# Attention of a streaming encoder step: one key/value group on each half of the partitions, scores on 64x64 tiles and values on 64-column tiles of TensorE

## The diff under test

The queries stay where normalisation leaves them (`qraw`); the columns of the query and gate weights and the rows of the output weights are permuted on the host, so that heads of key/value group 0 lie on partitions 0 to 63 and those of group 1 on 64 to 127. Scores of a chunk are eight 64x64-tile matmuls of 192 columns, values are matmuls into 64 output partitions of 256 columns each, and keys and values are kept once. The query gain moves from the key copy into the scaling of the queries. The five scheduled lists (DMA, ScalarE, VectorE, GpSimd, TensorE) are reordered, among them the loads, and the ring of earlier rows has 6 places in place of 8. The reordered lists are left out below.

```diff
-XR_RING = 8
+XR_RING = 6
-        vd = sb("vd", [P, 4, KVH, 2, HD])
+        vd = sb("vd", [P, 4, KVH, HD])
-        qbd = sb("qbd", [P, PAIRS, CHUNKS, 2, CHUNK])
-        kTd = sb("kTd", [P, KVH, KEYS + BAND])
-        kfd = sb("kfd", [P, 10, 2, HD])
+        kTa = sb("kTa", [P, KEYS + BAND])
...
             def load_frames(t):
-                if t == XR_RING // 2:
+                if t == 4:
                     sp.wait_ge(set_rows, 1)
                 if t >= XR_RING:
                     sp.wait_ge(st_psum, (t - XR_RING) // BATCH + 1)
...
-            def q_heads(n):
-                act.wait_ge(qn_ready, n + 1)
-                act.wait_ge(set_own, 3)
+            def sample_queries():
+
+                act.wait_ge(qn_ready, PAIRS)
+                act.wait_ge(set_own, 2)
                 for e in range(2):
                     rows = slice(e * HD, (e + 1) * HD)
-                    act.activation(qbd[rows, n, :, e, :], qraw[rows, n, 0:OWN].rearrange("p (c q) -> p c q", q=CHUNK), ACT.Copy)
-                    last = act.activation(qbs[rows, n, e, :], qraw[rows, n, OWN:Q], ACT.Copy)
+                    last = act.activation(qbs[rows, e, :, :], qraw[rows, :, OWN:Q], ACT.Copy)
...
             def q_scale(n):
                 dve.wait_ge(q_rinv, n + 1)
-                dve.tensor_tensor(qraw[:, n, :], qraw[:, n, :], qsv[:, n % 2, :], ALU.mult).then_inc(qn_ready, 1)
+                dve.wait_ge(next_in, 16)
+                dve.scalar_tensor_tensor(qraw[:, n, :], qraw[:, n, :], qgain, qsv[:, n % 2, :], ALU.mult,
+                                         ALU.mult).then_inc(qn_ready, 1)
-            def double_k():
-                ...
-                for e in range(2):
-                    dve.tensor_tensor(kfd[:, 8:10, e, :], heads(cache_k), qgain.unsqueeze(1).to_broadcast([P, 2, HD]),
-                                      ALU.mult)
-                    last = dve.tensor_tensor(kfd[:, 0:8, e, :], heads(flat(kraw[:, :, :])),
-                                             qgain.unsqueeze(1).to_broadcast([P, 8, HD]), ALU.mult)
...
             def y_attention(c):
-                for e in range(2):
-                    rows = slice(e * HD, (e + 1) * HD)
-                    src = T[2][rows, 0:wide].rearrange("p (n e q) -> p n e q", n=PAIRS, e=2)[:, :, e, :]
-                    dve.scalar_tensor_tensor(gate[rows, 0:4, cols], src, 0.5, gate[rows, 0:4, cols], ALU.mult,
-                                             ALU.mult).then_inc(ya_ready, 1)
+                dve.scalar_tensor_tensor(gate[:, 0:4, cols], T[2][:, 0:wide].rearrange("p (n q) -> p n q", n=PAIRS), 0.5,
+                                         gate[:, 0:4, cols], ALU.mult, ALU.mult).then_inc(ya_ready, 1)
...
             def keys_T(g):
-                for t, k in enumerate((g, 2 + g, 4 + g, 8 + g)):
-                    last = pe.transpose(bank[:, t * P:(t + 1) * P], kfd[:, k, :, :].rearrange("p e d -> p (e d)"), ident)
+                for t, keys in enumerate((kraw[:, 0, :], kraw[:, 1, :], kraw[:, 2, :], cache_k)):
+                    last = pe.transpose(bank[:, t * P:(t + 1) * P], keys, ident)
...
             def scores(c):
-                for n in range(PAIRS):
-                    last = pe.matmul(S[n // 2][:, n % 2 * BAND:(n % 2 + 1) * BAND],
-                                     qbd[:, n, c, :, :].rearrange("p e q -> p (e q)"),
-                                     kTd[:, n // 2, c * CHUNK:c * CHUNK + BAND], start=True, stop=True)
-                    if n % 2:
-                        last.then_inc(s_psum, 1)
+                for i in range(2):
+                    for g, half in ((0, 0), (1, 1), (0, 1), (1, 0)):
+                        rows, at = slice(g * HD, (g + 1) * HD), slice(half * CHUNK, (half + 1) * CHUNK)
+                        last = pe.matmul(S[g][at, i * BAND:(i + 1) * BAND], qraw[rows, 2 * i + half, c * CHUNK:(c + 1) * CHUNK],
+                                         kTa[rows, c * CHUNK:c * CHUNK + BAND], start=True, stop=True)
+                last.then_inc(s_psum, 1)
...
             def weigh_values(c):
-                for g in range(KVH):
-                    cols = slice(g * wide, (g + 1) * wide)
-                    first = v_first[:, g, :, :].rearrange("p e d -> p (e d)")
-                    second = v_second[rows, g, :, :].rearrange("p e d -> p (e d)")
-                    pe.matmul(T[2][:, cols], first, pTa[:, cols], start=True, stop=False)
-                    last = pe.matmul(T[2][:, cols], second, pTb[rows, cols], start=False, stop=True)
+                for v, p, keys in ((v_first, pTa, slice(0, P)), (v_second, pTb, rows)):
+                    for g in range(KVH):
+                        last = pe.matmul(T[2][g * HD:(g + 1) * HD, 0:wide], v[keys, g, :], p[keys, g * wide:(g + 1) * wide],
+                                         start=(p is pTa), stop=(p is pTb))
                 last.then_inc(pv_psum, 1)
```

More of the change, by code:

```diff
@@ L83 @@
 BATCHES = PRE // BATCH
[L84 to L87, removed]
+USES = [(u[:-1], int(u[-1])) if u[:3] not in ("pre", "out") else (u[:3], int(u[3:])) for u in ("akv0 akv1 akv2 akv3 gq0 pre0 pre1 pre2 pre3 gk0 gv0 gv1 pre4 gv2 pre5 pre6 pre7 pre8 pre9 aq0 aq1 "
+              "aq2 qs0 aq3 qs1 pre10 pre11 pre12 pre13 qs2 qs3 gate0 kT0 cT0 cT1 kS0 gate1 gate2 gate3 cnT0 cnT1 "
+              "gate4 gate5 gate6 as0 as1 as2 keT0 gate7 su0 su1 go0 go1 go2 pw0 pw1 oT0 oT1 out0 out1 out2 out3 "
+              "out4 out5 out6 out7").split()]
 USE = {u: n for n, u in enumerate(USES)}
@@ L213, in build @@
         on = sb("on", [P, 3, GH * GV])
+        sce = sb("sce", [P, PAIRS, 2 * P])
+        sco = sb("sco", [P, PAIRS, 2 * P])
+        sus = sb("sus", [P, 3, GH * GV])
+        cn = sb("cn", [P, 3, CD])
+        rpad = sb("rpad", [P, XR_RING * (D + 2) - (16 * PAIRS + 2 * 512 + 3 * GH * GV * 2 + 4 * PAIRS * P + 3 * CD)])
         el = ExitStack()
@@ L466, in _ @@
             load_window(1)
-            load_weights(0, range(1, 2))
+            load_weights(0, range(1, 3))
             load_window(2)
-            load_weights(0, range(2, 5))
+            load_weights(0, range(3, 4))
             load_window(3)
             load_window(4)
+            load_weights(0, range(4, 6))
             load_window(5)
-            load_weights(0, range(5, 7))
             load_window(6)
+            load_weights(0, range(6, 8))
+            load_weights(1, range(0, 2))
+            load_weights(1, range(3, 4))
+            load_weights(1, range(2, 3))
             load_window(7)
-            load_weights(0, range(7, 8))
-            load_weights(1, range(0, 5))
+            load_weights(1, range(4, 5))
             load_constants(N_FIRST, N_NEXT, next_in)
-            load_tile(0)
-            load_weights(1, range(5, 8))
-            load_tile(1)
+            load_weights(1, range(5, 6))
+            load_key_weights(0)
+            load_weights(1, range(6, 7))
+            load_key_weights(1)
+            load_weights(1, range(7, 8))
             load_weights(2, range(1, 2))
             load_weights(2, range(0, 1))
-            load_key_weights(0)
-            load_weights(2, range(3, 4))
[L486 to L490, removed]
+            load_frames(0)
+            load_weights(2, range(2, 3))
+            load_tile(0)
+            load_weights(2, range(4, 5))
+            load_frames(1)
+            load_weights(2, range(3, 4))
+            load_tile(1)
             load_tile(2)
@@ L497, in _ @@
             load_frames(3)
+            load_frames(4)
+            load_frames(5)
+            load_weights(3, range(3, 4))
+            load_tile(4)
             load_weights(3, range(0, 1))
-            load_tile(4)
-            load_frames(4)
+            load_weights(3, range(4, 5))
+            load_weights(3, range(1, 2))
+            load_tile(5)
             load_weights(3, range(2, 3))
-            load_tile(5)
-            load_weights(3, range(3, 4))
             load_tile(6)
-            load_weights(3, range(1, 2))
-            load_frames(5)
             load_tile(7)
             load_tile(8)
+            load_tile(9)
             load_frames(6)
@@ L511, in _ @@
             load_frames(8)
[L512 to L516, removed]
-            load_frames(9)
+            load_weights(3, range(5, 8))
+            load_frames(9)
+            load_tile(10)
+            load_tile(11)
+            load_weights(4, range(0, 1))
+            load_weights(4, range(3, 4))
+            load_tile(12)
+            load_weights(4, range(2, 3))
@@ L518, in _ @@
+            load_tile(13)
+            load_weights(4, range(1, 2))
+            load_weights(4, range(4, 5))
             load_frames(10)
             load_frames(11)
[L520 to L526, removed]
             load_frames(12)
             load_frames(13)
+            load_weights(4, range(5, 7))
@@ L538, in _ @@
             load_weights(6, range(0, 1))
-            load_weights(6, range(2, 3))
+            store_cache()
+            load_weights(6, range(1, 4))
```

(284 more changed lines are left out.)

277 lines of the change are left out of this document (110 added, 167 removed).

## The computation

```python
q = rmsnorm(aq.reshape(B, L, 8, 64), q_g)
k = rmsnorm(ak.reshape(B, L, 2, 64), k_g)
v = av.reshape(B, L, 2, 64)
k_all, v_all = concatenate([k_hist, k]), concatenate([v_hist, v])
# chunks of 64 frames; each sees a band of 192 keys
s = einsum('bnqhgd,bnkhd->bnhgqk', qb, kb) * 64 ** -0.5 - slopes * dist
m = max(max(s), sink)
p = exp(s - m)
w = p / (sum(p) + exp(sink - m))
o = einsum('bnhgqk,bnkhd->bnqhgd', w, vb)
y_attn = o * silu(ag)
y = concatenate([y_attn, y_gla, y_conv]) @ w_out
```

## Baseline

| | before |
|---|---|
| median of 3 runs | 221.22 us |
| the profiled execution's own time | 219.92 us |
| its span on the slowest core | 217.8 us |
| TensorE (PE) busy | 207.5 us, 95% |
| VectorE (DVE) busy | 160.3 us, 74% |
| ScalarE (ACT) busy | 121.7 us, 56% |
| GpSimd (POOL) busy | 30.2 us, 14% |

### Profiler output for the unedited kernel

How to read it: one execution, slowest core, us unless ns; L and a number is a source line. 1 busy time by engine, 2 the same in 40 slices (tenths; PEclk the granted TensorE clock), 3 DMA queues, 4 the chain that set the end, 5 groups by cost and what they waited for, 6 DMA issues and landing times.

```text
span 217.8 us, 3978 instructions; the slowest of 8 cores (215.3 to 217.8 us)
## 1 busy us (share of the span) xinstructions
PE 207.5 (95%) x1407; PEld 185.1 (85%) x1407; DVE 160.3 (74%) x404; ACT 121.7 (56%) x281; POOL 30.2 (14%) x49
## 2 busy tenths in 40 slices
PE   8399999999999999999999999799999998999995
PEld 8399999999998499996965749689998876799994
DVE  0287966488548986768988789998979999985311
ACT  2578734667637448429866308879986745342000
POOL 3000003101011690001150004600000005000000
PEclk9969999999999999999999999999999999999999
DMA  5999699699996299990985200026523064068831
GB/s 100 251 286 310 202 237 298 199 242 297 331 359 222 75 289 349 235 321 38 247 291 168 67 30 3 0 55 190 147 94 99 2 141 112 0 155 141 183 80 50
DMA packets 19139, 37.54 MB, mean 172 GB/s; under 512 B 3504, under 2 KB 9008, under 8 KB 18992
## 3 DMA queue, kind: packets, MB, share of 16 engines
q1 hardware_dynamic: 19120, 37.30, 60.0%
HBM read 35.82 MB, written 1.47 MB: 171 GB/s over the span
## 4 chain that ended last, share of the span: by engine, by line
PE 68%; DVE 19%; DMA 6%; issue 3%; SPq 1%; ACT 0%; POOL 0%; DVEq 0%
PE J L1690 14%; PE J L1736 13%; PE S L1779 11%; PE T L1713 6%; PE J L1702 5%; PE J L2021 4%; PE J L1724 4%; DMA xres<-window 3%; DMA first_raw<-w_conv 3%; DVE wl L1066 3%; PE S L1713 2%; DVE wl L1064 2%; PE T L1757 1%; PE S L2021 1%; PE S L1964 1%
## 5 line engine op out<-in xcount | busy, mean ns | idle before, releaser
L1690 PE MATMUL J<-xh,wh 128*128 128x264 f32 (+1 forms) x112 | 33.4, 298 | 0.0
L1690 PE MATMUL J<-xl,wh 128*128 128x264 f32 (+1 forms) x112 | 32.3, 289 | 0.0
L1690 PE MATMUL J<-xh,wl 128*128 128x264 f32 (+1 forms) x112 | 32.3, 288 | 0.0
L671 ACT ACTIVATE wh<-wraw,const 128x512 fp32r<-128x512 f32 (+2 forms) x40 | 25.3, 672 | 8.3 <-PE J L1690 4.3
L1736 PE MATMUL J<-wk,xp 128*128 128x144 f32 x224 | 29.3, 286 | 0.0
L1736 PEld LDWEIGHTS J<-wk,xp 128*128 128x128 f32 x224 | 28.4, 190 | 0.7 <-issue 0.5
L1064 DVE SCALAR_TENSOR_TENSOR wl<-wraw,const,wh 128x512 fp32r<-128x512 f32 (+2 forms) x40 | 26.3, 695 | 1.5 <-ACT wh L671 1.3
L1181 DVE SCALAR_TENSOR_TENSOR acc<-u,cwh,acc 128x294 f32<-128x294 f32 x60 | 27.1, 517 | 0.1
L1779 PE MATMUL S<-xr,kt 128*128 128x512 f32 x56 | 24.9, 593 | 0.0
L595 POOL TENSOR_TENSOR rinv<-msq,mhalf 128x1 f32<-128x1 f32 x14 | 15.9, 1141 | 61.3 <-ACT junk L680 61.3
L1690 PEld LDWEIGHTS J<-xh,wh 128*128 128x128 f32 x112 | 21.2, 189 | 0.5 <-issue 0.3
(11 more groups left out here) (287 smaller groups left out, 495.8 us busy)
## 6 DMA issues: line engine op xcount, KB each, us to landing
xp<-earlier SPq DMA_DIRECT2D x14, 512.0 KB, 8.8
xr<-earlier_rows SPq DMA_DIRECT2D x14, 512.0 KB, 8.5
wraw<-w_out SPq DMA_DIRECT2D x16, 256.0 KB, 4.3
first_raw<-w_conv SPq DMA_DIRECT2D x8, 256.0 KB, 7.9
wraw<-w_q SPq DMA_DIRECT2D x8, 256.0 KB, 8.0
wraw<-w_ag SPq DMA_DIRECT2D x8, 256.0 KB, 5.7
wraw<-w_gates SPq DMA_DIRECT2D x8, 256.0 KB, 4.1
xo<-window SPq DMA_DIRECT2D x8, 243.0 KB, 8.4
```

Source lines behind the costliest of these rows:

```text
L671: act.activation(weights(g, k, 0, WIDTHS[g])[0], raw, ACT.Copy, scale=scale).then_inc(w_hi, 1)
L1690: last = pe.matmul(bank[0:n, 0:xb - xa], w, x[:, k, xa:xb], start=(k == 0 and m == 0), stop=(k == KT - 1 and m == 2))
```

## A guess before measuring

TensorE and VectorE, both nearly full from 130 to 190 us, must both give time: VectorE's 3.7 us, a little more from order, hardly above TensorE's 6.4, up to 1 us lost early; sum about -4.7, so 216.5 us (213.0 to 220.8).

## Measured

Change in run time: -3.3%.

The kernel takes 214.26 us against 221.16 us for the kernel before, a ratio of 0.967 (95% interval 0.961 to 0.974): 3.3% faster. Measured once more on another chip it was 214.74 us, 0.968 (0.963 to 0.974). One execution of the first four took 233.21 us, with two cores granted a TensorE clock of only 0.87, and is left out of the ratio.

What follows compares the result with a forecast made beforehand.

Steps and rivals of the forecast that it cites:

- Tiles on different rows and columns overlap: TensorE's attention scores: quarter-array matmuls on different tiles run four at a time, inferred from four records giving way after 0.45 us.
- Scores 1.27 to 0.64 us a chunk: TensorE's score matmuls: sixteen records, four at a time, save 0.63 us a chunk, 2.5 us over four chunks.
- Values, 3.4 us saved: TensorE's value matmuls: 32 records of an estimated 0.21 us each, in overlapping pairs, save half, 3.4 us.
- The key transposes, forecast at 0.5 us: TensorE's key transposes: half of them go, saving about 0.5 us.
- VectorE gives 3.7 us in the stretch, and that roughly bounds the end: VectorE, 130 to 190 us: loses key doubling (about 1.9 us) and half the gating; the end can move by 3.7 us.
- Ring of 6 and new load order cost up to 1 us early: Before 130 us, where TensorE never starves: the shorter ring and new load order lose up to 1 us.
- The new order: Reordered lists: may close idle time or put VectorE's splits behind the output projection; no size given beyond "a little more".
- a little more where the new order closes idle time: End of the kernel: may move slightly beyond VectorE's 3.7 us through closed idle time; no size given.
- the upper bound of 6.4 us: TensorE's total saving from scores, values and key transposes; the end hardly moves by more than this.

## Afterwards

### Why the prediction was right, and where a step was off

The forecast was 216.5 us (213.0 to 220.8) and faster; measured were 214.26 and, on another chip, 214.74 us, against 221.2 us before. The main cause is that the new attention takes work from the two engines that are both nearly full from 130 to 190 us: TensorE's matmuls overlap on different tiles of the array, and VectorE no longer doubles keys or gates each chunk in two halves. Put back alone, TensorE's full-width matmuls lengthened the stretch from the finished states to the output projection from 54.5 to 56.8 us, VectorE's work alone to 57.0 us, both together to an estimated 58.7 us at the full clock; with both put back the kernel took 227.71 us where the kernel before took 227.0 us on the same chip. The kernel before has 59.1 us there, and 0.6 us more for a group of transposes that the new order moves into the stretch; the 1.0 us that is left over is TensorE's, and the key transposes are about 0.6 us of it.

- **Tiles on different rows and columns overlap: right.** The prediction took this from four short records of the kernel before, on two tiles that differ in columns only, that gave way after 0.45 us. It holds for rows too: with the same matmuls all on one tile the kernel took 223.84 us, 9.1 us more, and overlap of columns alone would leave half of the scores' 2.74 us, where 0.81 us were measured. The Trainium skill states it too, in "TensorEngine Tiling (Array Packing)", section "Key Properties": different tiles can load and multiply in parallel. The trace agrees, with a chunk's scores in 2.74 us on one tile and in 0.81 us on four.
- **Scores 1.27 to 0.64 us a chunk: mis-sized.** Measured is 0.81 us, so four chunks gave 1.9 us (5.1 to 3.2) and not 2.5. The sum divided the serial time by four and left out the end of the group: the sixteen weight loads span 0.53 us, and the next full-width load starts 0.28 us after the last of them. The Trainium skill says in the same section that changing the tiling mode drains TensorE; this gap agrees with it, though no run separates the drain from the last matmuls' own length.
- **Values, 3.4 us saved: right within what the chunks show.** 1.83 us a chunk became 1.01 us, 3.3 us in all. What the prediction left out is the small fifth chunk, 1.24 us to 0.48 us. The key transposes, forecast at 0.5 us, gave about 0.6.
- **VectorE gives 3.7 us in the stretch, and that roughly bounds the end: somewhat too large, and wrong as a bound.** With this work back VectorE was 3.1 us busier in the stretch, as the last gatings lie behind it, and the stretch was 2.5 us longer. But the limit was not VectorE's alone: the two engines held each other up at different places, so the savings nearly add, 2.3 and 2.5 us apart and 4.2 us together.
- **Ring of 6 and new load order cost up to 1 us early: not seen.** From 20 to 100 us TensorE was busy 79.7 of 80 us before and 79.9 after (means of the cores), and the stretch began at 128.9 to 129.0 us on average, where it had begun at 129.8 us, of which the moved transposes are 0.6 us. With cores up to 4 us apart the rest shows no gain either, only no loss.
- **The new order: left without a price, and it is worth something.** The new attention in the old order had a stretch of 55.9 us, about 2.0 us longer than in the new one after the moved group is counted, with TensorE idle 5.1 us in it against 2.4 us. With the old amount of work the new order took away none of TensorE's idle time (3.0 us in both orders). It is not a cause of its own, but it collects what shorter work leaves as waits.

The total doesn't follow from its terms: 3.7 us from VectorE less 1 us lost early is 2.7 us, and the forecast of 4.7 holds 2.0 us more, for which only "a little more where the new order closes idle time" was given. The measured gain is 6.9 us (the mean span of the cores fell by about 6 us), about 2 us beyond the forecast: the loss early on did not happen, VectorE's saving did not cap the gain, and VectorE's term, 3.7 us for the 2.5 us that came through, was too large and hid a part of that. The over-estimate for the scores touched only the upper bound of 6.4 us, which the gain went past. That the 2.0 us without a source are about what the order turned out to be worth is luck. What stays open is about 0.4 us of TensorE's work in the stretch, and why on some cores of the kernel after TensorE waits up to 1.4 us longer for VectorE.

### What to carry to other kernels

In these traces a matmul that fills half or a quarter of TensorE costs what a full one costs, unless its neighbours in the list lie on other tiles; so pair them, and count the end of the group, about 0.15 us here, against groups that last less than 1 us. When two engines are both above 90% in a stretch, take work from both: put back alone, each engine's work cost 2.3 to 2.5 us, both together 4.2. After such a change order the lists again, and judge the new order with the new work: there it was worth about 2 us, and with the old work it took away no wait.

### What the runs showed of the hardware

- The cost of a record of these matmuls hardly depends on how much of the array it uses: 128x128 with 192 columns took 1.27 us for 8 records (0.16 us each), 64x64 with 192 columns on one tile 2.74 us for 16 (0.17 us each).
- Value matmuls that use all 128 rows and lie side by side on two column halves overlap as well: eight records take 1.01 us, and 1.87 us when they all lie on one half and run group by group.
- VectorE's gating of 256 columns takes as long on 128 partitions as on 64, 413 and 418 ns, so splitting it by partitions doubled its cost.
- The chips differ. On one, whose mean granted clock was 0.96, the kernel before took 227.0 us; on the other two, at about 1.00, 221.2 and 222.4 us. There the kernel with the full-width matmuls put back had its stretch in 56.8 us at a granted clock of 1.00, 57.5 us at 0.98 and 58.5 us at 0.95, so kernels are compared on cores with equal clock: two kernels with the same ratio of 0.983 had costs of 2.3 and 2.5 us in the stretch.
